# Expert weights in whole rows of 1408 columns, with six accumulating banks

## The edit

Gate and up weights come one block of 128 contraction rows at a time, each row whole (1408 columns), so that a slot has 8 + 8 + 11 = 27 pieces. The three column blocks of the gate accumulate in banks 0 to 2 and those of the up projection in banks 3 to 5; the order is up of this slot, gate of the next, down of this slot. There are nine raw buffers, and the rest is written over the raw weight; six head buffers; a raw buffer is loaded again once TensorE is done with it. ScalarE and VectorE run four pieces ahead. Transposes use banks 6 and 7, which the down projection uses too. SyncE reads the owners when the first slot that needs one comes up. The last slot makes its three products and then its three turns between the up and down pieces. Some semaphores of other stages are shared, with the same order of work.

```diff
-PIECES = 18
-GRAN = 4
-LEAD = 3
+PIECES = 2 * KT + PT
+RAWS = 9
+HEADS_M = 6
+LEAD = 4
+G_COLS = [512, 512, 384]
+G_AT = [0, 512, 1024]
 def granule_order():
-    order = [("gu", 0, GU0, i) for i in range(4)]
+    order = [("gate", 0, k) for k in range(KT)]
     for s in range(SLOTS):
-        order += [("gu", s, j, i) for j in (GU1, GU2) for i in range(4)]
+        order += [("up", s, k) for k in range(KT)]
         if s + 1 < SLOTS:
-            order += [("gu", s + 1, GU0, i) for i in range(4)]
-        order += [("down", s, None, i) for i in range(6)]
+            order += [("gate", s + 1, k) for k in range(KT)]
+        order += [("down", s, c) for c in range(PT)]
...
-        raw_m = [at(f"raw_m{r}", [P, 2048], at_moe + 8192 * r) for r in range(GRAN)]
-        head_m = [at(f"head_m{r}", [P, 2048], at_moe + 8192 * (GRAN + r), F32R) for r in range(GRAN)]
-        rest_m = [at(f"rest_m{r}", [P, 2048], at_moe + 8192 * (2 * GRAN + r), F32R) for r in range(GRAN)]
+        raw_m = [at(f"raw_m{r}", [P, D_PART], at_moe + 5632 * r) for r in range(RAWS)]
+        rest_m = [at(f"rest_m{r}", [P, D_PART], at_moe + 5632 * r, F32R) for r in range(RAWS)]
+        head_m = [at(f"head_m{r}", [P, D_PART], at_moe + 5632 * (RAWS + r), F32R) for r in range(HEADS_M)]
...
# SyncE: the loads
-                if g >= GRAN:
-                    sp.wait_ge(gran_split, g - GRAN + 1)
+                if g >= RAWS:
+                    sp.wait_ge(gran_done, g - RAWS + 1)
+                w = D if kind == "down" else D_PART
+                src = a[{"gate": "moe_wg", "up": "moe_wu", "down": "moe_wd"}[kind]][0, owner, k * P:(k + 1) * P, :]
+                sp.dma_start(raw_m[slot][:, 0:w].rearrange("p (o n) -> p o n", o=1), src.rearrange("o p n -> p o n")) \
+                  .then_inc(gran_landed[slot], 16)
...
# TensorE
+                def projection(g, at_, hf, k, base):
                     pe.wait_ge(gran_split, g + 1)
+                    rs, hs = at_ % RAWS, at_ % HEADS_M
+                    for j, (c, w) in enumerate(zip(G_AT, G_COLS)):
+                        for x, v in ((XH[hf], head_m[hs]), (XH[hf], rest_m[rs]), (XL[hf], head_m[hs])):
+                            last = pe.matmul(bank[base + j][:, 0:w], x[:, k, :], v[:, c:c + w],
+                                             start=(k == 0 and v is head_m[hs] and x is XH[hf]),
+                                             stop=(k == KT - 1 and x is XL[hf]))
                     last.then_inc(gran_done, 1)
...
+                def iteration(i, hf):
...
+                    for k in range(KT):
+                        if k == 0:
+                            pe.wait_ge(u_ready, PRIMED + 3 * s)
+                        projection(g0 + N_UP + k, z + N_UP + k, hf, k, 3)
+                        if k == 1:
+                            pe.wait_ge(xs_landed[1 - hf], 16 * i + 16)
+                            pe.wait_ge(ys_ready, PRIMED + 2 * s)
+                            rows_turned(s + 1, 1 - hf, 0)
+                        if k == 3:
+                            rows_turned(s + 1, 1 - hf, 1)
+                    for k in range(KT):
+                        if k == 0:
+                            pe.wait_ge(sg_ready, 3 * s + 3)
+                            pe.wait_ge(turn_rest, q0 + 1)
+                        if k == 4:
+                            pe.wait_ge(turn_rest, q0 + 2)
+                        projection(g0 + N_GATE + k, z + N_GATE + k, 1 - hf, k, 0)
+                        if k == 1:
+                            hidden_turned(s, 0, 6)
+                        if k == 3:
+                            pe.wait_ge(turn_rest, q0 + 2)
+                            hidden_turned(s, 1, 7)
+                        if k == 5:
+                            pe.wait_ge(turn_rest, q0 + 3)
+                            hidden_turned(s, 2, 6)
+                    pe.wait_ge(turn_rest, q0 + 5)
+                    for c in range(PT):
+                        down(g0 + N_DOWN + c, z + N_DOWN + c, c)
...
# ScalarE, for each piece: head of piece p + LEAD
+                    act.wait_ge(gran_landed[at_ % RAWS], landed)
+                    if at_ >= HEADS_M:
+                        act.wait_ge(gran_done, g - HEADS_M + 1)
+                    act.activation(head_m[at_ % HEADS_M][:, 0:w], raw_m[at_ % RAWS][:, 0:w], ACT.Copy) \
+                       .then_inc(gran_head, 1)
...
# VectorE, for each piece: rest of piece p + LEAD; the products of a slot follow pieces 7, 8 and 9
+                    dve.wait_ge(gran_head, 2 * PIECES * i + at_ + 1)
+                    dve.tensor_tensor(rest_m[at_ % RAWS][:, 0:w], raw_m[at_ % RAWS][:, 0:w], head_m[at_ % HEADS_M][:, 0:w],
                                       ALU.subtract).then_inc(gran_split, 1)
```

More of the change, by code:

```diff
@@ L526, in build @@
         h_scaled = sem("tokens_scaled")
-        gran_landed = [sem(f"granule_landed{r}") for r in range(GRAN)]
+        gran_landed = [sem(f"granule_landed{r}") for r in range(RAWS)]
         gran_head = sem("granule_head")
@@ L622, in granule @@
             def granule(g, owner):
-                kind, s, j, i = ORDER[g]
-                slot = g % GRAN
-                if g >= GRAN:
-                    sp.wait_ge(gran_split, g - GRAN + 1)
[L628 to L638, removed]
+                kind, s, k = ORDER[g]
+                slot = g % RAWS
+                if g >= RAWS:
[4 more added lines that the diff above has]
+                  .then_inc(gran_landed[slot], 16)
             def slot_rows(s):
@@ L664, in experts_in @@
                 sp.wait_ge(tile_done, BASE_FFN[1])
[L665 to L670, removed]
+                first = RAWS + 3
+                for g in range(first):
                     granule(g, owner[0])
@@ L674, in experts_in @@
                 stored = 0
-                for g in range(GRAN + 3, len(ORDER)):
+                for g in range(first, len(ORDER)):
                     s = ORDER[g][1]
+                    p = (g - KT) % PIECES
+                    t = (g - KT) // PIECES
+                    if s == EXPERTS and len(owner) == EXPERTS:
+                        sp.wait_ge(owner_ready, 1)
+                        for d in range(OVER):
+                            owner.append(bass.ds(sp.value_load(exi[0:1, d:d + 1], min_val=0, max_val=EXPERTS - 1), 1))
                     granule(g, owner[s])
-                    p = (g - 4) % PIECES
-                    t = (g - 4) // PIECES
-                    if p == 10 and t >= 1:
+                    if p == 13 and t >= 1:
                         slot_out(stored)
                         stored += 1
-                    if p == 11 and t + 2 < SLOTS:
-                        sp.wait_ge(turn_done, 5 * t if t >= 1 else 2)
+                    if p == 14 and t + 2 < SLOTS:
+                        sp.wait_ge(turn_done, 5 * t - 1 if t >= 1 else 2)
                         slot_rows(t + 2)
@@ L1196, in experts @@
             def experts():
-                def granule(g, slot, s, hf, j, i, n, wait_x=None):
+                def projection(g, at_, hf, k, base):
                     pe.wait_ge(gran_split, g + 1)
[L1201 to L1225, removed]
-                    last.then_inc(gran_done, 1)
@@ new lines, in projection, with down @@
+                    last.then_inc(gran_done, 1)
+                def down(g, at_, c):
+                    pe.wait_ge(gran_split, g + 1)
+                    rs, hs = at_ % RAWS, at_ % HEADS_M
+                    for b in range(2):
+                        for x, v in ((UTH, head_m[hs]), (UTH, rest_m[rs]), (UTL, head_m[hs])):
+                            last = pe.matmul(bank[6 + b][:, :], x[:, c, :], v[:, b * 512:b * 512 + 512],
+                                             start=(c == 0 and x is UTH and v is head_m[hs]),
+                                             stop=(c == PT - 1 and x is UTL))
+                    last.then_inc(gran_done, 1)
@@ L1232, in turn, with rows_turned @@
+                def turn(b, src, chunks):
                     for c in range(chunks):
-                        last = pe.transpose(bank[4 + static % 2][:, c * P:(c + 1) * P], src(c), ident)
+                        last = pe.transpose(bank[b][:, c * P:(c + 1) * P], src(c), ident)
                     last.then_inc(turn_done, 1)
-                def iteration(i, hf, more=True):
+                def rows_turned(s, buf, half):
+                    turn(6 + half, lambda c: xs[buf][:, (4 * half + c) * P:(4 * half + c + 1) * P], 4)
@@ L1243, in iteration @@
[L1243 to L1267, removed]
-                            pe.wait_ge(u_ready, PRIMED + 3 * s + 2)
-                            turn(q0 + (3 if more else 1), y0 + (3 if more else 1), lambda c: U[:, (4 + c) * P:(5 + c) * P], 4)
-                        if p == 9:
-                            pe.wait_ge(u_ready, PRIMED + 3 * s + 3)
-                            turn(q0 + (4 if more else 2), y0 + (4 if more else 2), lambda c: U[:, (8 + c) * P:(9 + c) * P], 3)
```

(211 more changed lines are left out.)

84 lines of the change are left out of this document (24 added, 60 removed).

## The program it belongs to

```python
def swiglu(h, wg, wu, wd):
    return (jax.nn.silu(h @ wg) * (h @ wu)) @ wd

def moe_swiglu(h, w_router, wg, wu, wd):
    logits = (h @ w_router).astype(jnp.float32)
    top_v, top_i = lax.top_k(logits, TOP_K)
    w_top = jax.nn.softmax(top_v, axis=-1)
    gate = jnp.sum(jax.nn.one_hot(top_i, N_EXPERTS, dtype=jnp.float32) * w_top[..., None], axis=-2)
    out = jnp.zeros_like(h)
    for e in range(N_EXPERTS):
        out = out + gate[..., e:e + 1].astype(h.dtype) * swiglu(h, wg[e], wu[e], wd[e])
    return out
```

## Where the time went without the edit

| | us |
|---|---|
| median of 3 runs | 2452.86 |
| lowest, highest | 2446.54, 2454.05 |
| the profiled execution's own time | 2459.73 |
| its span in the profile | 2457.9 |

### Its profile

How to read it: one execution, slowest core, us unless ns; L and a number is a source line. 1 busy time by engine, 2 the same in 40 slices (tenths; PEclk the granted TensorE clock), 3 DMA queues, 4 the chain that set the end, 5 groups by cost and what they waited for, 6 DMA issues and landing times.

```text
span 2457.9 us, 29643 instructions
## 1 busy us (share of the span) xinstructions
PE 2320.2 (94%) x10990; PEld 1826.1 (74%) x10990; DVE 1443.2 (59%) x1993; ACT 1162.5 (47%) x1469; POOL 544.9 (22%) x230
## 2 busy tenths in 40 slices
PE   6999999999999999889999999999958899999998
PEld 5766777788787667667877778777845688787786
DVE  4276674611252676768878888888856580244332
ACT  3244342222232444367767677676734652243333
POOL 3211324444423113200000000000012344433242
PEclk9999999999989999999999999999978999999999
DMA  7211238823343111399999999999952233222231
GB/s 213 61 44 44 73 104 249 250 77 95 108 117 89 43 44 53 106 365 367 361 361 360 349 357 359 367 369 358 354 205 68 82 87 103 86 69 69 66 97 60
DMA packets 380948, 435.46 MB, mean 177 GB/s; under 512 B 12929, under 2 KB 287793, under 8 KB 380849
## 3 DMA queue, kind: packets, MB, share of 16 engines
q1 hardware_dynamic: 359124, 401.79, 49.0%
q10 hardware_dynamic: 19420, 23.95, 3.2%
q0 software_dynamic: 2304, 8.39, 0.9%
HBM read 409.97 MB, written 22.02 MB: 176 GB/s over the span
## 4 chain that ended last, share of the span: by engine, by line
PE 56%; issue 32%; DVE 6%; DMA 3%; ACT 2%; POOL 1%; ACTq 0%; DVEq 0%; SPq 0%; POOLq 0%
PE bank L816 20%; PE bank L820 10%; PE bank L1080 5%; PE bank L1346 5%; DMA mod_raw<-in_w_mod_dram 2%; PE bank L1055 2%; PE bank L1116 2%; PE bank L1097 2%; PE bank L857 1%; PE bank L861 1%; PE bank L963 1%; DVE mod_sum L2091 1%; PE bank L836 1%; PE bank L1385 1%; PE bank L1369 1%
## 5 line engine op out<-in xcount | busy, mean ns | idle before, releaser
L757 POOL TENSOR_TENSOR rest<-raw,head 128x1024 fp32r<-128x1024 f32 (+1 forms) x210 | 523.5, 2498 | 1072.8 <-ACT head L1476 1072.8
L2368 DVE TENSOR_TENSOR rest_m<-raw_m,head_m 128x2048 fp32r<-128x2048 f32 (+2 forms) x270 | 567.8, 2112 | 141.7 <-ACT head_m L1537 141.1
L1537 ACT ACTIVATE head_m<-raw_m 128x2048 fp32r<-128x2048 f32 (+2 forms) x270 | 477.5, 1776 | 212.4 <-DMA raw_m<-in_moe_wg_dram 82.4
L1476 ACT ACTIVATE head<-raw 128x1024 fp32r<-128x1024 f32 (+1 forms) x210 | 225.6, 1078 | 261.4 <-PE bank L820 193.2
L816 PE MATMUL bank<-HH,head 128*128 128x512 f32 x760 | 308.5, 406 | 13.8 <-ACT ZS L1861 7.2
L816 PE MATMUL bank<-HL,head 128*128 128x512 f32 x760 | 302.8, 398 | 0.0
L1214 PE MATMUL bank<-head_m,XH 128*128 128x512 f32 (+1 forms) x720 | 280.7, 390 | 19.1 <-DVE rest_m L2368 18.0
L1214 PE MATMUL bank<-rest_m,XH 128*128 128x512 f32 (+1 forms) x720 | 271.6, 377 | 0.0
L1214 PE MATMUL bank<-head_m,XL 128*128 128x512 f32 (+1 forms) x720 | 271.4, 377 | 0.0
L820 PE MATMUL bank<-HH,rest 128*128 128x512 f32 x760 | 192.6, 395 | 0.0
L816 PEld LDWEIGHTS bank<-HH,head 128*128 128x128 f32 x760 | 144.6, 190 | 55.2 <-ACT head L1476 10.8
(11 more groups left out here) (422 smaller groups left out, 3846.7 us busy)
## 6 DMA issues: line engine op xcount, KB each, us to landing
raw_m<-in_moe_wd_dram SPq DMA_DIRECT2D x75, 1024.0 KB, 8.4
raw_m<-in_moe_wg_dram SPq DMA_DIRECT2D x60, 1024.0 KB, 6.9
raw_m<-in_moe_wu_dram SPq DMA_DIRECT2D x60, 1024.0 KB, 8.2
raw<-in_w_in_dram SPq DMA_DIRECT2D x110, 512.0 KB, 4.0
raw_m<-in_moe_wg_dram SPq DMA_DIRECT2D x30, 768.0 KB, 5.8
raw_m<-in_moe_wu_dram SPq DMA_DIRECT2D x30, 768.0 KB, 4.6
raw<-in_w_o_dram SPq DMA_DIRECT2D x24, 512.0 KB, 3.7
mod_raw<-in_w_mod_dram ACTq DMA_DIRECT2D x12, 1024.0 KB, 6.5
```

Source lines behind the costliest of these rows:

```text
L757: pool.tensor_tensor(rest[slot][:, 0:kt, :], raw[slot][:, 0:kt, :], head[slot][:, 0:kt, :], ALU.subtract).then_inc(weights_split, 1)
L1476: act.activation(head[slot][:, 0:kt, :], raw[slot][:, 0:kt, :], ACT.Copy).then_inc(head_done, 1)
L1537: act.activation(head_m[slot][:, 0:width], raw_m[slot][:, 0:width], ACT.Copy).then_inc(gran_head, 1)
L2368: dve.tensor_tensor(rest_m[slot][:, 0:width], raw_m[slot][:, 0:width], head_m[slot][:, 0:width], ALU.subtract).then_inc(gran_split, 1)
```

## A guess before measuring

Transfers with short rows were taken to bound the expert stage, with TensorE the limit after. 30 - 6 - 2 = 22 us less gave 2431 us, 8 times in 10 between 2416 and 2449.

## On the chip

Run time went down by 1.6%.

The changed kernel takes 2413.49 us (median of 4 runs, 2410.07 to 2416.32) where the kernel before takes 2453.45: a ratio of 0.9842, 95% interval 0.9819 to 0.9864, or 40.0 us less. The profiled execution of after has a span of 2412.2 us, 45.7 less than that of before; the traced execution of before, at 2459.73 us, was itself 6 us slower than the median of its runs, so the two traces lie further apart than the medians.

A forecast was written before the change was run, and what follows sets the result against it.

The forecast's parts named there:

- The step that failed: Expert stage: gate and up rows move 287 to 294 GB/s; rows moving like 4096-byte ones cut a slot's transfers to 45 us.
- the transfers full all the time: Expert stage, about 1037 to 1810 us: transfers run at a share of 0.9 to 1.0 all the time.
- TensorE becomes the limit: Expert stage: without its waits TensorE needs 48.7 us a slot, where a slot takes about 50.7, and so becomes the limit.
- rows of 5632 bytes move about as rows of 4096: Gate and up loads: 5632-byte rows assumed to move like 4096-byte rows, at 409 GB/s.
- VectorE's split of 1408 columns: Expert stage: about 1.62 us a split, making VectorE's work 44.5 us a slot, still under TensorE's 48.7.
- the time to be gained a slot: Expert stage: at most 15 x 2.0 = 30 us can go.
- Given back: Expert stage: 0.4 us a slot, 6 us, because TensorE frees raw buffers; about 2 us more in the last slot.
- the last slot turns its hidden rows behind all products: Last slot of the expert stage: this order costs about 2 us more.

## Afterwards

### Why the prediction was right in its direction and wrong in its cause and size

**What the measured gain is.** The stage works through 15 slots; in each, one expert's weights meet up to 128 tokens. A piece of weights lands in a raw buffer, ScalarE writes its rounded head and VectorE the rest, and in the kernel before the buffer is loaded again only after this split. The gain comes from smaller pieces. Cutting the granules of the kernel before (1 MB and 768 KB) in two, with its short gate and up rows, its four banks, its order and its 4 MB of raw buffers kept, gave 2414.25 us; the change gives 2413.49, before 2453.45. Both then stand at TensorE's own 48.3 us a slot, where before takes 51.0. The likely way is the turnover of the buffers: landing and split (4.2 us for a granule of 1 MB) add up, over four buffers, to 49.4 of the slot's 51.0 us, and with halves over eight buffers to 39.7 of 48.3. This way is argued from sums; what the run shows is that smaller pieces in more buffers, in the same memory, are the cause.

**The step that failed: rows of 2048 and 1536 bytes move only 287 to 294 GB/s, so long rows lift the transfers, and these are what TensorE waits for.** The prediction took the stretch from 1316 to 1324 us for all gate and up weights. By the size of its packets (one a row) it holds almost only rows of 1536 bytes, those of the small granules. Just ahead of it, in the same trace, rows of 2048 bytes moved 387 GB/s. The lines are of the kernel before, 1316 to 1324 and 1304 to 1312 us, and then of the kernel before with halved granules, 1342 to 1346 us (rows of 1536 bytes) and 1330 to 1338 us (rows of 2048):

```profile
DMA packets 1560, 2.32 MB, mean 290 GB/s; under 512 B 49, under 2 KB 1558, under 8 KB 1560
DMA packets 1557, 3.10 MB, mean 387 GB/s; under 512 B 47, under 2 KB 47, under 8 KB 1556
```

```profile
DMA packets 941, 1.35 MB, mean 338 GB/s; under 512 B 61, under 2 KB 941, under 8 KB 941
DMA packets 1601, 3.09 MB, mean 386 GB/s; under 512 B 94, under 2 KB 94, under 8 KB 1601
```

So rows of 2048 bytes, those of eight of a slot's twelve gate and up granules, could move 387 GB/s before, as much as with halved granules. And not all of the loss of the 1536-byte rows was their length, since they moved 338 GB/s with halved granules. Nor were the transfers full all the time, as the prediction has it: their share was 0.79 from 1300 to 1304 us. The whole stage moved 360 GB/s before and 381 with halved granules and the same gate and up rows. Long rows alone in the kernel before gave 10 us (2441.79), which fits the landings of its 1 MB granules, 6.5 to 7.9 us in place of 6.9 to 8.4. Rows of 1408 bytes in the changed kernel cost 20.6 us of the 40 (2434.06), at 369 GB/s and a share of 1.03 in the middle of the stage, so the length does count once it is short enough. With halved granules long rows gave nothing (2413.70 against 2414.25). That short rows lay apart in memory was no cause (2456.46 when they did not).

**Right: TensorE becomes the limit.** Forecast 48.7 us a slot, measured 48.28; TensorE is busy 100.00 of 100 us in the middle of the stage. Right too: rows of 5632 bytes move about as rows of 4096 (425 GB/s in one window, against 409), and VectorE's split of 1408 columns takes 1620 ns (forecast 1.62 us), under TensorE's time.

**Mis-sized: the time to be gained a slot.** The prediction divided TensorE's waits in the profile, 18.0 + 9.5 + 2.3 us in 750, over the slots: 2.0 us a slot, 30 us in all. By the traces the slot fell by 51.01 - 48.28 = 2.73 us, 41 us in all. A matmul of 512 columns shows 0.39 us in the timeline while the next starts 0.23 us after it, so these waits count each stall 0.16 us short and small ones not at all. The starts of TensorE's instructions from 1100 to 1700 us, compared with the median step of their shape, lose 3.2 us a slot before and 0.5 after, which agrees with the 2.73.

**Given back: next to nothing.** The prediction set 6 us aside because in the changed kernel TensorE alone frees the raw buffers; they did not come, as TensorE's waits for a rest are 0.3 us in the whole stage. It set 2 us aside because the last slot turns its hidden rows behind all products; these came as 1.2 (24.16 us between the last two stores before, 25.36 after).

**Left out: the beginning of the stage.** The rows of the first slot are stored 11.65 us earlier. Of this 2.4 us lie ahead of TensorE's first expert product, which starts at 1037.0 us before and at 1034.6 after. From that product to the store it takes 87.0 and 77.7 us, 9.3 less, of which one and a half slots at 2.73 explain 4.1. Some of the rest is scatter: the kernel before with the owners read later, no faster than before (2450.62 us), takes 85.1. Before, TensorE waited 4.9 us for its fifth granule at 1048 us; after, its waits in the stage last 1.3 us at most. The halved granules do the same, 78.7 us from the product to the store, with the owners read as early as before and no more than 4 MB loaded ahead of the stage. So neither the later reading of the owners nor the nine loads issued ahead is needed for it. The granted clock averaged 0.93 from 1030 to 1050 us and 0.97 from 1050 to 1100 before, and 1.00 in both after, which is 2.9 us at most; ahead of that, from 980 to 1030 us, it was lower after (0.86) than before (0.96).

**What stays open.** Halving shortens the split's hold, the landing and the step in which TensorE is fed, and doubles the number of buffers, all at once; which of them counts most was not taken apart, and more buffers of 1 MB were not tried. In the changed kernel the nine buffers, with the rest written over the raw weight, were not undone one by one; the runs show only that they are not needed for this time.

### What to carry to other kernels

A rate in GB/s of one window is no ceiling of a row length. Look first at which rows are in the window, and at other windows with the same rows: here the same trace had 290 GB/s in one stretch of 8 us, with rows of 1536 bytes, and 387 in another 12 us earlier, with rows of 2048. When transfers look full, add up for each buffer of the ring the time from its issue to its release and divide by the number of buffers. If that is the stage's time, and the consumer starts on every piece just as it lands, no read-ahead is left. This sign does not tell whether turnover or bandwidth binds: the changed kernel with rows of 1408 bytes showed it too, with ScalarE waiting 137.8 of 600 us for landings, at a share of 1.03. What tells them apart is a run with smaller pieces, the same rows and the same memory.

### What the runs showed of the hardware

Twice as many transfers, splits and signals cost nothing that shows here: with halved granules of 512 and 384 KB the stage moved 381 GB/s from 1100 to 1700 us, with 5.2 transfers in flight in the mean; the kernel before, with granules of 1 MB and 768 KB, moved 360 with 2.9. The Trainium skill, in "DMA: Bandwidth & Descriptors", section "Measured (HBM→SBUF, 128 partitions, SWDGE, issued from GpSimd)", asks for transfers of at least 1 MiB to reach three quarters of the peak. Its table is of another path of issue; this case does not bear the rule out for loads that SyncE issues with several in flight.

The length of a packet has a price: packets of 1408 bytes took 65 ns in the changed kernel with short rows, and those of 5632 bytes 222 ns in the changed kernel (means from 1100 to 1700 us). Over 16 engines that would be 348 and 406 GB/s, an estimate from these two means. Packets of 1536 bytes took 75.5 ns in the mean before and 70.9 with halved granules.
